# Turning the row order of odd experts in the gather and scatter tables of a mixture-of-experts layer

## What was changed

For an odd expert, rank r is looked up at r + 15 - 2 (r mod 16) instead of r: the rows run backwards inside every block of 16. Even experts keep their order. The same turned ranks build both tables. To do so, a constant `turn` holds 15 - 2 (r mod 16), and VectorE builds, for each of four token tiles and both choices, the list iota_r + parity * turn, which the one-hot comparison then reads in place of iota_r.

```diff
+        turn = sb("turn", [P, CAP])
+        parity = sb("parity", [P, NT, 2])
...
+            pool.iota(turn[:], pattern=[[0, CAP // 16], [-2, 16]], base=15, channel_multiplier=0,
                       allow_small_or_imprecise_dtypes=True).then_inc(consts, 1)
...
-            pe.wait_ge(consts, 10)
+            pe.wait_ge(consts, 11)
...
-            def rank_onehot(t):
+            def row_ranks(t):
 
                 for k in range(2):
-                    dve.tensor_scalar(r_all[:, 2 * t + k, :], iota_r[:], rank[:, t, k:k + 1], None, ALU.is_equal
-                                      ).then_inc(rv_ready, 1)
+                    dve.scalar_tensor_tensor(r_all[:, 2 * t + k, :], turn[:], parity[:, t, k:k + 1], iota_r[:],
+                                             ALU.mult, ALU.add).then_inc(rows_ranked, 1)
+
+            def rank_onehot(t, pass_=0):
+                dve.wait_ge(rows_ranked, 2 * NT * pass_ + 2 * t + 2)
+                for k in range(2):
+                    dve.tensor_scalar(r_all[:, 2 * t + k, :], r_all[:, 2 * t + k, :].bitcast(F32),
+                                      rank[:, t, k:k + 1], None, ALU.is_equal).then_inc(rv_ready, 1)
 
             def route(t, ranks_of=None):
...
+                link(dve.tensor_scalar(gidx[:, 0:2], ei8[:, 0:2], 1, None, ALU.bitwise_and))
+                link(dve.tensor_copy(parity[:, t, :], gidx[:, 0:2]))
+                row_ranks(t)
                 dve.wait_ge(gexp_done, t + 1)
...
+                dve.wait_ge(tab_step, 5 * p + 1)
                 for t in range(NT):
-                    rank_onehot(t)
+                    row_ranks(t)
+                for t in range(NT):
+                    rank_onehot(t, p + 1)
```

More of the change, by code:

```diff
@@ L224, in build @@
             ("np_ready", "rv_ready", "tab_ps", "tab_step", "tab_ready", "xg_clear"))
+        rows_ranked = sem("rows_ranked")
         gidx_copied, sidx_copied = sem("gidx_copied"), sem("sidx_copied")
@@ L395, in _ @@
                       allow_small_or_imprecise_dtypes=True).then_inc(consts, 1)
+            pool.iota(turn[:], pattern=[[0, CAP // 16], [-2, 16]], base=15, channel_multiplier=0,
+                      allow_small_or_imprecise_dtypes=True).then_inc(consts, 1)
             pool.iota(idv[:].rearrange("p t k -> p (t k)"), pattern=[[P, NT], [T, 2]], base=1, channel_multiplier=1,
@@ L918, in mix_dve @@
                 stats_j = dve.to_reg(j + 1)
-                dve.wait_ge(consts, 10)
+                dve.wait_ge(consts, 11)
                 dve.wait_ge(stats, stats_j)
```

## What the kernel has to compute

```python
# 8 groups of 8 experts; per token the best group, and in it the best 2 experts
g_idx = argmax(h @ w_rg)                        # 512 tokens
top_l, top_i = top_k(e_logits_of_group, 2)
gate = p_g * softmax(top_l)
eid = g_idx * 8 + top_i                         # 1024 assignments to 64 experts
# for each expert e, on its own rows xe (any order):
hid = silu(xe @ w_gate[e]) * (xe @ w_up[e])     # 1024 -> 512
y_rows = hid @ w_down[e]                        # 512 -> 1024
x = x + sum over the token's two experts of gate * y_row
```

## Baseline

| | |
|---|---|
| median of 3 runs | 1424.8 us |
| profiled execution, its own time | 1426.84 us |
| its span in the profile | 1425.1 us |
| TensorE busy | 1189.8 us (83%) |
| VectorE busy | 389.4 us (27%) |
| ScalarE busy | 239.4 us (17%) |
| GpSimd busy | 161.1 us (11%) |
| mean granted TensorE clock | 0.95 of full |
| HBM read | 453.63 MB |
| DMA over the span | 323 GB/s mean |

### Its profile

The page is one execution under the profiler, slowest core; times in us unless marked ns, Lnnn a source line. Parts: engine busy times, 40 slices in busy tenths (PEclk is TensorE's granted clock), DMA queues, the critical chain, the costliest instruction groups (busy, mean ns, idle before and its releaser), DMA issues. The chain is left out here.

```text
span 1425.1 us, 16987 instructions
## 1 busy us (share of the span) xinstructions
PE 1189.8 (83%) x5606; PEld 607.0 (43%) x5606; DVE 389.4 (27%) x729; ACT 239.4 (17%) x368; POOL 161.1 (11%) x290
## 2 busy tenths in 40 slices
PE   7999999999849987788788878788887888778880
PEld 5888888888723332232222322222232223223220
DVE  5755555654621111111111111111111111111114
ACT  5433223332201111011000110110011001100111
POOL 1000000000011111111111111111111111111101
PEclk9999999999969999999999999999999999999995
DMA  8633223335299999999999999999999999999954
GB/s 276 235 91 101 88 88 98 94 103 192 83 364 400 408 410 414 413 406 412 408 414 413 416 412 420 414 420 417 411 414 413 411 404 411 405 415 410 413 211 177
DMA packets 75858, 459.86 MB, mean 323 GB/s; under 512 B 13248, under 2 KB 13248, under 8 KB 26560
## 3 DMA queue, kind: packets, MB, share of 16 engines
q1 hardware_dynamic: 70560, 451.23, 79.8%
q0 software_dynamic: 5280, 8.40, 1.8%
HBM read 453.63 MB, written 10.81 MB: 326 GB/s over the span
## 5 line engine op out<-in xcount | busy, mean ns | idle before, releaser
L664 PE MATMUL bank<-ring,arena 128*64 128x512 f32 x2048 | 504.4, 642 | 165.3 <-DMA ring<-in_w_up 163.3
L664 PEld LDWEIGHTS bank<-ring,arena 128*64 128x64 f32 x2048 | 152.0, 146 | 515.0 <-issue 312.3
L688 PE MATMUL y_ps<-ring,arena 128*64 128x512 f32 x1024 | 233.9, 598 | 3.2 <-ACT arena L824 1.0
L1094 DVE COPY arena<-bank 128x512 f32<-128x512 f32 x64 | 44.3, 691 | 688.8 <-PE bank L652 688.8
L514 PE MATMUL bank<-ring_r 128*128 128x512 f32 x640 | 200.5, 395 | 10.0 <-DVE ring_r L876 10.0
L824 ACT ACTIVATE arena<-bank 128x256 f32<-128x256 f32 x64 | 24.6, 384 | 654.9 <-PE bank L676 654.9
L514 PEld LDWEIGHTS bank<-ring_r 128*128 128x128 f32 x640 | 120.0, 190 | 34.2 <-issue 10.0
L514 PE MATMUL bank<-ring_r,arena_r 128*128 128x512 f32 x320 | 125.4, 392 | 0.0
L688 PEld LDWEIGHTS y_ps<-ring,arena 128*64 128x64 f32 x1024 | 69.2, 136 | 119.9 <-issue 114.7
L436 POOL DMA_INDIRECT y_rows<-arena,sca_idx x64 | 56.9, 890 | 552.2 <-issue 521.5
L1104 DVE COPY arena<-y_ps 64x512 f32<-64x512 f32 x64 | 44.3, 693 | 152.4 <-PE y_ps L688 152.4
(11 more groups left out here) (147 smaller groups left out, 626.7 us busy)
## 6 DMA issues: line engine op xcount, KB each, us to landing
ring<-in_w_gate SPq DMA_DIRECT2D x128, 1024.0 KB, 19.9
ring<-in_w_up SPq DMA_DIRECT2D x128, 1024.0 KB, 28.5
ring<-in_w_down SPq DMA_DIRECT2D x128, 1024.0 KB, 28.7
arena<-in_w_in SPq DMA_DIRECT2D x56, 512.0 KB, 3.6
ring<-y_rows SPq DMA_DIRECT2D x4, 1024.0 KB, 8.0
arena<-in_w_out SPq DMA_DIRECT2D x7, 512.0 KB, 3.3
ring<-in_xT SPq DMA_DIRECT2D x4, 512.0 KB, 7.6
resid<-in_x SPq DMA_DIRECT2D x1, 2048.0 KB, 7.8
```

Of the source, the lines that this page charges most:

```text
L664: last = pe.matmul(bank[b][k * CAP:(k + 1) * CAP, :], xs[b][:, c, :], ring[:, 3 * s + k, c * FE:(c + 1) * FE], start=(c == 0), stop=(c == ...
L688: last = pe.matmul(bank[4 + b][h * CAP:(h + 1) * CAP, :], hidT[:, c, :], ring[:, 3 * s + DOWN, c * D + h * HALF:c * D + (h + 1) * HALF], s ...
L1094: dve.tensor_copy(xs[b].rearrange("p c r -> p (c r)"), bank[6]).then_inc(xs_ready, 1)
```

## Forecast, written ahead of the run

The prediction took the weight stream on the DMA engines to bound the kernel, the last engine setting the end. 1424.8 us - 10 for balanced rows + 0.5 for overhead gave 1415.3 us, range 1409 to 1424.

## Measured

The edit hardly moved the run time (-0.27%).

The kernel after takes 1421.64 us (median of 16 runs, 1420.35 to 1422.71) against 1425.42 us before (16 runs beside them, 1424.36 to 1426.75). The ratio is 0.9973, 95% interval 0.9967 to 0.998: 3.8 us faster (2.9 to 4.7), where 9.5 us were forecast. The profiled execution took 1421.85 us, its span is 1420.1 us.

What follows compares the result with a forecast made beforehand.

Steps and rivals of the forecast that it cites:

- They do not finish together, and the last one sets the end: End of the expert loop's weight stream: DMA share falls from 1.02 to 0.59 at 1366 us, then fades; last engine decides.
- the work left, spread evenly: Work left at 1366 us, 5.8 us per engine if even, would end near 1372 instead of 1382: 10 us.
- Turning brings all engines to about 70 rows: Row traffic each way: engine 0 gets 101 rows, engine 15 at most 37; turning odd experts brings both to about 70.
- The guess of 37 experts at size 32 and 27 at size 16: Split of the 3232 table rows by transfer size, if each of the 128 issues adds 16 closing packets to 5280.
- About 0.2 us a row: Engine time per row, from 64 rows each way per engine taking 25.7 us; 31 rows twice then make 12 us.
- I take 10: Gain taken at the end of the weight stream: 10 us, beside 12 us off the fullest engine by row count.
- Overhead: Router: two small links and two 64-wide operations per tile, some 0.85 us, mostly hidden; about 0.5 us reaches the loop's start.
- Slower, if the last engine is a high one (one of those with few rows), slow by itself: End of stream: turning adds up to 33 rows each way to that engine, 13 us, for 1438 us; slower 0.11.

## Review

### Why the direction was right and the size was not

**Main cause of the 3.8 us.** The weight stream bounds the expert loop, each DMA engine works through its own share, and the last one sets the end. Before, engines that carried low rows carried most rows and finished last; turning odd experts took the fullest from 101 to 78 rows each way. In the traces the last weight packet ended at 1379.9 us instead of 1385.1, and the last down product and the end of the kernel came 5.0 us earlier with it (up to 0.9 us of this came from a router that ended earlier in that trace). With the change's instructions kept but no row turned the time was that of before (ratio 1.0002, 0.9992 to 1.0012), so the gain is the order's. With no row moved at all the engines finished within 2.5 us of each other instead of over 19 us. Making the imbalance larger and then smaller (142 and 81 rows on the fullest engine, with every transfer at least 32 rows) moved the time to 1433.1 and 1418.1 us, on both sides of the 1425.8 before.

**"They do not finish together, and the last one sets the end": right.** The prediction read this from the fading DMA share. The size that it drew from it was right too: the work left, spread evenly, would end near 1372 us, and the mean finish of the 16 engines is 1371.7 us before and 1372.3 after.

**"Turning brings all engines to about 70 rows" (row r goes to engine r mod 16): wrong, the first step that failed.** Transfers of 32 and 64 rows give pairs of consecutive rows to an engine. Of a 21-row expert ten engines carried two rows and five none. Turning within 16 rows then shuffles rows 0 to 15 among engines 0 to 7 only. The fullest engine kept 78 rows, not 70: 23 rows fewer each way instead of 31. Turning every expert shows it best: under r mod 16 it is a mirror image and worth nothing, by pairs it takes the fullest engine from 101 to 85 rows, and it gained 2.4 us (ratio 0.9983). The guess of 37 experts at size 32 and 27 at size 16 was wrong too (7 at 64, 16 at 32, 41 at 16, which also make 3232 table rows); that the fullest engine's 101 rows came out the same is luck, since r mod 16 with the true counts gives 94. At the prediction's own 0.2 us a row this step takes 12.4 us down to 9.2, so it is the smaller part of the miss.

**"About 0.2 us a row", and 12 us off the end: mis-sized, the larger part.** The change gave 3.8 us for 23 rows twice, 0.08 us a row. The two kernels with transfers of at least 32 rows give 15.0 us for 61 rows each way, 0.12 us a row, at which 23 rows twice would be 5.6 us. The prediction divided the whole time of the row queue by its rows; a row's own packet took 0.177 us on average. So a row taken off the fullest engine was worth only half to seven tenths of its packet time at the end of the kernel.

**"I take 10": perfect balance assumed.** The 10 us are what is gained when all engines finish at the mean (13.4 us by the packet records, as the last engine finished at 1385.1 us and not at 1382). After the change the last one still finished 7.6 us later than the mean. Eight engines with 72 to 78 rows finished at 1374.5 us or later and eight with 49 to 57 rows at 1370.1 or earlier, which is the map of pairs; and one engine finished alone, 3.5 us after the next (1379.9 against 1376.4 us), which no count of rows explains.

**Overhead: right.** The added work is 0.80 us per token tile, and most of it fell into idle time: with the change's instructions and no row turned the first gather was issued 0.3 us later than before (404.78 against 404.46 us).

**"Slower, if the last engine is a high one (one of those with few rows), slow by itself": did not happen as feared, but one engine is late.** With no rows in the way no engine lagged by more than 2.5 us. With gathers one can: the last engine finished 4.0 us after the next before the change, 3.5 us after it with the change, and 5.4 us with gathers alone, but 0.8 us with scatters alone. The prediction said that no row shows one engine alone; its own last window does nearly, as a share of 0.08 from 1380 to 1384 us is little more than one engine of 16. The Trainium skill (DMA: Bandwidth & Descriptors, Latency and other measured facts) has engines 7 and 15 as usually slower in traces. The stream without rows shows no such engine; whether the late one with gathers is one of them, the packet records don't say.

**Open.** Why the rows taken off the fullest engine were worth so little is not known. The late engine was there before and after, by 4.0 and 3.5 us, so it kept the end late in both and does not explain the low price between them. It does go with another puzzle: 78 rows on the fullest engine took 1421.6 us, while 81 rows, with transfers of at least 32 rows, took 1418.1, and in that trace no engine was alone at the end (1376.1 and 1376.2 us). The position of a gathered row in SBUF differs between the two, and gathers hold up weight packets; whether those hold-ups gather on certain engines was not tried. Nor is the split of the 3.8 us settled: turned against plain was worth 4.0 us with gathers alone and 1.1 us with scatters alone, each of these four times known to about 2 us either way.

### What to carry to other kernels

When a stream on all DMA engines bounds a kernel, look at how the DMA share falls at its end: a fade over many microseconds says that some engines carry more, and the area under it is an upper estimate of what balance can give (10 to 13 us here, of which 3.8 came). Look also for a share that stays near one engine's (1/16, 0.06) for some us: that engine is late by itself, and moving rows among the others does not help it. Before balancing small transfers, find out from the packets how rows are dealt out for each size of transfer, since a permutation that fits one size only shuffles among already full engines in another. Price a row by changing the load on the fullest engine: here it was worth 0.08 to 0.12 us, its packet took 0.177.

### What the runs showed of the hardware

- Rows of an indirect transfer of 4 KB rows: one per engine for 16 rows; pairs, starting over after 32 rows, for 32 and 64 (21 rows: ten engines with two, one with one, five with none).
- A gather into SBUF costs a full weight stream far more than a scatter of the same bytes: 41 us against 12.4 us for 1024 rows of 4 KB. With gathers the loop ran at 411 GB/s, with scatters alone at 422, without rows at 421. Around a gather's rows weight packets took longer: 1947 of them over 350 ns with gathers alone, 12 with scatters alone.
- With gathers beside the weight stream one DMA engine finished 3.5 to 5.4 us after all others in four of the traces (before, the change, the instructions without the turn, gathers alone with no turn), and 0.0 to 2.6 us after them in the four others with gathers. With scatters alone or no rows it was 0.2 to 1.2 us.
- Skipped table entries were nearly free: with every entry skipped the row queue's 5280 packets took 0.2% of the engines' time, an average of 10 ns each.
